# Transformer block: PSUM operands for the statistics and low parts of two normalisations, another way to sum the late tiles, and the square root moved

## What was changed

- In variance and factor the small columns (sum, sum of squares, variance, root, intermediate products) are kept in the first 16 columns of the half's row bank in PSUM, and the order of the operations differs a little; the mean stays in st[:, 7], and the factor goes to st[:, 6].
- h for the low parts that VectorE makes is written to a PSUM bank and not to hh, and read from there. The square of tile 7 and its addition also go by PSUM.
- late_parts adds X of the late tiles, before their product, to the running sum, a full tile at a time, ahead of the first late tile. late_sum then adds the gated product straight from its bank, and no longer reads the finished X.
- On ScalarE the root of half 0 stands ahead of a panel split.
- TensorE waits for sum_half where it waited for z_half, before it reuses a bank.

```diff
             def root(h):
                 act.wait_ge(var_done, 2 * L + h)
-                act.activation(st[:, 4, 2 * h:2 * h + 2], st[:, 3, 2 * h:2 * h + 2], ACT.Sqrt).then_inc(std_done, 1)
+                act.activation(psum[:, ROW_BANK[L][h], 10:12], psum[:, ROW_BANK[L][h], 8:10],
+                               ACT.Sqrt).then_inc(std_done, 1)
...
             def make(h, m):
                 act.wait_ge(xhat_done, 8 + 16 * (L - 1) + 8 * h + m + 1)
-                act.activation(hh[:, m, part(h)], X[:, m, part(h)], ACT.Identity,
+                to = psum[:, LOW_BANK[L], 0:HALF] if m in LOW_DVE[h] else hh[:, m, part(h)]
+                act.activation(to, X[:, m, part(h)], ACT.Identity,
                                bias=mod[:, 1, m:m + 1], scale=mod[:, 0, m:m + 1]).then_inc(h_made, 1)
...
                 for i in range(late):
                     square_half(L, i, 0)
-                split_before(p0 - 1)
                 root(0)
                 if L == 2:
                     square_half(2, 0, 1)
+                split_before(p0 - 1)
                 split_before(p0)
...
+            def late_parts(L):
+
+                for i, m in enumerate(LATE[L]):
+                    dve.wait_ge(x_scaled, 8 * (L - 1) + m + 1)
+                    dve.wait_ge(s_added, S0[L] + LATE[L][0] - 1 + i)
+                    dve.tensor_tensor(scr[:, 0, :], scr[:, 0, :], X[:, m, :], ALU.add).then_inc(s_added, 1)
...
             def late_sum(L, i, h):
...
-                dve.tensor_tensor(scr[:, 0, part(h)], scr[:, 0, part(h)], X[:, LATE[L][i], part(h)],
-                                  ALU.add).then_inc(sum_half, 1)
+                m = LATE[L][i]
+                dve.scalar_tensor_tensor(scr[:, 0, part(h)], psum[:, late_bank(L, i, h), part(h)], mod[:, 4, m:m + 1],
+                                         scr[:, 0, part(h)], ALU.mult, ALU.add).then_inc(sum_half, 1)
...
             def variance(L, h):
                 ts = slice(2 * h, 2 * h + 2)
+                stats = psum[:, ROW_BANK[L][h], 0:16]
                 dve.wait_ge(stats_ready, 2 * (L - 1) + h + 1)
-                link(dve.tensor_reduce(st[:, 0:2, ts],
+                dve.wait_ge(q_half, ZH0[L] + len(LATE[L]) * (h + 1))
+                link(dve.tensor_reduce(stats[:, 0:4].rearrange("p (i t) -> p i t", i=2),
                                        bank(SUM_BANK).rearrange("p (i t c) -> p i t c", i=2, c=P), AX.X, ALU.add))
-                link(dve.scalar_tensor_tensor(st[:, 2, ts], st[:, 0, ts], D ** -2.0, st[:, 0, ts], ALU.mult, ALU.mult))
-                link(dve.scalar_tensor_tensor(st[:, 3, ts], st[:, 1, ts], 1.0 / D, st[:, 2, ts], ALU.mult, ALU.subtract))
-                dve.tensor_scalar(st[:, 3, ts], st[:, 3, ts], 0.0, EPS, ALU.max, ALU.add).then_inc(var_done, 1)
-                dve.tensor_scalar(st[:, 7, ts], st[:, 0, ts], 1.0 / D, None, ALU.mult)
+                link(dve.tensor_scalar(st[:, 7, ts], stats[:, 0:2], 1.0 / D, None, ALU.mult))
+                link(dve.scalar_tensor_tensor(st[:, 2, ts], stats[:, 0:2], 1.0 / D, st[:, 7, ts], ALU.mult, ALU.mult))
+                link(dve.scalar_tensor_tensor(stats[:, 6:8], stats[:, 2:4], 1.0 / D, st[:, 2, ts],
+                                              ALU.mult, ALU.subtract))
+                dve.tensor_scalar(stats[:, 8:10], stats[:, 6:8], 0.0, EPS, ALU.max, ALU.add).then_inc(var_done, 1)
 
             def factor(L, h):
                 ts = slice(2 * h, 2 * h + 2)
+                stats = psum[:, ROW_BANK[L][h], 0:16]
                 dve.wait_ge(std_done, 2 * L + h)
-                link(dve.reciprocal(st[:, 5, ts], st[:, 4, ts]))
-                link(dve.tensor_tensor(st[:, 6, ts], st[:, 5, ts], st[:, 5, ts], ALU.mult))
-                link(dve.tensor_tensor(st[:, 6, ts], st[:, 6, ts], st[:, 3, ts], ALU.mult))
-
-                dve.scalar_tensor_tensor(st[:, 5, ts], st[:, 6, ts], 3.0, st[:, 5, ts], ALU.subtract,
+                link(dve.reciprocal(st[:, 5, ts], stats[:, 10:12]))
+                link(dve.tensor_tensor(stats[:, 12:14], stats[:, 8:10], st[:, 5, ts], ALU.mult))
+                link(dve.tensor_tensor(stats[:, 14:16], stats[:, 12:14], st[:, 5, ts], ALU.mult))
+
+                dve.scalar_tensor_tensor(st[:, 6, ts], stats[:, 14:16], 3.0, st[:, 5, ts], ALU.subtract,
                                          ALU.mult).then_inc(stats_small, 1)
...
             def low(L, h, k):
                 dve.wait_ge(h_hi_done, 8 + 16 * (L - 1) + 8 * h + k + 1)
-                dve.tensor_tensor(h_lo[:, k, part(h)], hh[:, k, part(h)], h_hi[:, k, part(h)].bitcast(F32),
+                src = psum[:, SUM_BANK if k == 0 and h == 0 else LOW_BANK[L], 0:HALF]
+                dve.tensor_tensor(h_lo[:, k, part(h)], src, h_hi[:, k, part(h)].bitcast(F32),
                                   ALU.subtract).then_inc(h_low_dve, 1)
 
             def norm_halves(L):
                 last = len(LATE[L]) - 1
+                late_parts(L)
                 if L == 2:
                     late_tile(2, 0, 0)
```

More of the change, by code:

```diff
@@ L104 @@
 ROW_BANK = {1: [7, 5], 2: [7, 1]}
+LOW_BANK = {1: 4, 2: 0}
 SUMS_AT, ROWS_AT = (4, 1), (13, 5)
@@ L110 @@
 ZH0 = {1: 0, 2: 2}
-S0 = {1: 0, 2: 6, 3: 10}
+S0 = {1: 0, 2: 7, 3: 14}
+QA0 = {1: 0, 2: 6, 3: 10}
 Q0 = {1: 4, 2: 11, 3: 16}
@@ L705, in last_norm @@
                     ins.then_inc(last_turned, 1)
-                pe.wait_ge(q_added, S0[3] + 6)
+                pe.wait_ge(q_added, QA0[3] + 6)
                 columns(2 * TT, scr[:, 1, :]).then_inc(stats_ready, 1)
@@ L740, in rows @@
                         ins = pe.transpose(psum[:, ROW_BANK[L][h], to:to + P],
-                                           st[:, (7, 5)[i], 2 * h + t:2 * h + t + 1].broadcast_to([P, P]), ident[:, :])
+                                           st[:, (7, 6)[i], 2 * h + t:2 * h + t + 1].broadcast_to([P, P]), ident[:, :])
                 ins.then_inc(rows_ready, 1)
@@ L1114, in _ @@
                     else:
-                        pe.wait_ge(z_half, ZH0[2] + 3 * h + i - 1)
+                        pe.wait_ge(sum_half, ZH0[2] + 3 * h + i - 1)
                     if h == 0:
@@ L1160, in square @@
                 if m >= 2:
-                    act.wait_ge(q_added, S0[L] + max(m - 2, 1))
+                    act.wait_ge(q_added, QA0[L] + max(m - 2, 1))
                 act.activation(scr[:, 2 + m % 2, :], X[:, m, :], ACT.Square).then_inc(sq_done, 1)
@@ L1217, in square_half @@
                 act.wait_ge(z_half, n + 1)
[L1218 to L1222, removed]
+                if m < KT - 1:
+                    act.wait_ge(q_added, QA0[L] + m - 2)
+                to = psum[:, ROW_BANK[L][h], 0:HALF] if m == KT - 1 else scr[:, 2 + m % 2, part(h)]
+                act.activation(to, X[:, m, part(h)], ACT.Square).then_inc(sq_half, 1)
             def norm_halves(L):
@@ L1238, in make @@
                     act.wait_ge(xhat_done, 8 + 16 * (L - 1) + 8 * h + m + 1)
-                    act.activation(hh[:, m, part(h)], X[:, m, part(h)], ACT.Identity,
+                    to = psum[:, LOW_BANK[L], 0:HALF] if m in LOW_DVE[h] else hh[:, m, part(h)]
+                    act.activation(to, X[:, m, part(h)], ACT.Identity,
                                    bias=mod[:, 1, m:m + 1], scale=mod[:, 0, m:m + 1]).then_inc(h_made, 1)
                     act.wait_ge(h_made, 7 + 14 * (L - 1) + 7 * h + m)
-                    act.activation(h_hi[:, m, part(h)], hh[:, m, part(h)], ACT.Copy).then_inc(h_hi_done, 1)
+                    act.activation(h_hi[:, m, part(h)], to, ACT.Copy).then_inc(h_hi_done, 1)
                 for i in range(late):
                     square_half(L, i, 0)
-                split_before(p0 - 1)
                 root(0)
@@ L1284, in last_norm @@
                 act.wait_ge(last_turned, 1)
-                act.wait_ge(q_added, S0[3] + 6)
+                act.wait_ge(q_added, QA0[3] + 6)
                 act.activation(scr[:, 3, :], bank(5), ACT.Square).then_inc(sq_done, 1)
@@ L1512, in squares @@
                 if m > 1:
-                    dve.wait_ge(q_added, S0[L] + m - 1)
+                    dve.wait_ge(q_added, QA0[L] + m - 1)
                 a = scr[:, 2, :] if m == 1 else scr[:, 1, :]
@@ L1576, in norm, with late_bank @@
                                              ALU.mult).then_inc(stats_small, 1)
+            def late_bank(L, i, h):
+                return 5 - h if L == 1 else (LATE[L][i] + h) % 2
+            def late_parts(L):
[3 more added lines that the diff above has]
+                    dve.tensor_tensor(scr[:, 0, :], scr[:, 0, :], X[:, m, :], ALU.add).then_inc(s_added, 1)
             def late_tile(L, i, h):
@@ L1580, in late_tile @@
                 m = late[i]
-                b = 5 - h if L == 1 else (m + h) % 2
                 if h == 0:
@@ L1585, in late_tile @@
                     dve.wait_ge(panels_used, (0, B_MIX, B_FFN2)[L] - len(late) + i + 1)
-                dve.wait_ge(x_scaled, 8 * (L - 1) + m + 1)
```

(31 more changed lines are left out.)

## What the kernel has to compute

```python
x = layer_norm(x, ln_in_g, ln_in_b)
ada = (silu(c) @ w_ada + b_ada).reshape(..., 3, 3, D)        # mod(i, j) = ada[:, i, j]
h = x * (1.0 + mod(0, 1)) + mod(0, 0)
x = layer_norm(ALPHA * x + 0.5 * mod(0, 2) * swiglu(h, ffn1_w_in, ffn1_w_out), ln1_g, ln1_b)
h = x * (1.0 + mod(1, 1)) + mod(1, 0)
x = layer_norm(ALPHA * x + mod(1, 2) * token_mixer(h, ...), ln2_g, ln2_b)
h = x * (1.0 + mod(2, 1)) + mod(2, 0)
x = layer_norm(ALPHA * x + 0.5 * mod(2, 2) * swiglu(h, ffn2_w_in, ffn2_w_out), ln3_g, ln3_b)
```

## Baseline

| | |
|---|---|
| median of three runs | 1152.12 us |
| the profiled execution | 1151.4 us |
| its span in the trace | 1149.6 us |
| PE busy | 1114.8 us (97%) |
| VectorE (DVE) busy | 523.4 us (46%) |
| ScalarE (ACT) busy | 407.4 us (35%) |
| GpSimd (POOL) busy | 530.1 us (46%) |

### Profiler output for the unedited kernel

How to read it: one execution, slowest core, us unless ns; L and a number is a source line. 1 busy time by engine, 2 the same in 40 slices (tenths; PEclk the granted TensorE clock), 3 DMA queues, 4 the chain that set the end, 5 groups by cost and what they waited for, 6 DMA issues and landing times.

```text
span 1149.6 us, 15415 instructions
## 1 busy us (share of the span) xinstructions
PE 1114.8 (97%) x5596; PEld 909.3 (79%) x5596; DVE 523.4 (46%) x876; ACT 407.4 (35%) x641; POOL 530.1 (46%) x274
## 2 busy tenths in 40 slices
PE   7999999999999899999999999989999999999997
PEld 4788888888888887775478888879888888888886
DVE  5578765312121567357837775784422221111113
ACT  4452323223222273257712322337422222232222
POOL 1435554444444353458725543545545444444440
PEclk9999999999999999899999999999999999999999
DMA  9455545323233262110036554313433332233321
GB/s 374 158 189 206 193 167 178 102 89 99 86 101 90 85 231 75 64 58 17 19 103 234 178 185 148 123 57 104 139 137 115 109 128 91 87 91 95 101 67 74
DMA packets 52372, 142.13 MB, mean 124 GB/s; under 512 B 5728, under 2 KB 11872, under 8 KB 51040
## 3 DMA queue, kind: packets, MB, share of 16 engines
q1 hardware_dynamic: 51312, 136.25, 35.7%
q10 hardware_dynamic: 1008, 5.17, 1.2%
HBM read 139.31 MB, written 2.10 MB: 123 GB/s over the span
## 4 chain that ended last, share of the span: by engine, by line
PE 77%; issue 10%; DVE 5%; POOL 5%; ACT 2%; DMA 0%; ACTq 0%; POOLq 0%; DVEq 0%
PE psum L612 24%; PE psum L614 24%; PE psum L613 24%; POOL w_lo L535 4%; POOL Pr L570 1%; ACT Pr L1420 1%; PE psum L1023 1%; PE psum L907 1%; PE psum L972 1%; PE psum L942 1%; PE psum L629 0%; DVE X L1634 0%; DVE h_lo L1646 0%; PE psum L643 0%; DVE st L1617 0%
## 5 line engine op out<-in xcount | busy, mean ns | idle before, releaser
L535 POOL TENSOR_TENSOR w_lo<-raw,w_hi 128x1024 fp32r<-128x1024 f32 x184 | 453.4, 2468 | 539.4 <-ACT w_hi L1142 539.0
L612 PE MATMUL psum<-h_hi,w_hi 128*128 128x512 f32 (+1 forms) x1016 | 385.6, 380 | 5.7 <-DVE h_lo L1646 5.5
L614 PE MATMUL psum<-h_hi,w_lo 128*128 128x512 f32 (+1 forms) x1016 | 382.7, 377 | 0.0
L613 PE MATMUL psum<-h_lo,w_hi 128*128 128x512 f32 (+1 forms) x1016 | 382.6, 377 | 0.0
L1142 ACT ACTIVATE w_hi<-raw 128x1024 fp32r<-128x1024 f32 x184 | 192.9, 1052 | 161.0 <-PE psum L614 109.6
L612 PEld LDWEIGHTS psum<-h_hi,w_hi 128*128 128x128 f32 x1016 | 192.0, 189 | 43.9 <-DVE h_lo L1646 6.6
L614 PEld LDWEIGHTS psum<-h_hi,w_lo 128*128 128x128 f32 x1016 | 192.0, 189 | 35.1
L613 PEld LDWEIGHTS psum<-h_lo,w_hi 128*128 128x128 f32 x1016 | 192.1, 189 | 34.2
L1728 DVE SCALAR_TENSOR_TENSOR acc<-ada_raw,cact,acc 128x512 f32<-128x512 f32 x98 | 139.2, 1454 | 16.9 <-DMA ada_raw<-in_ada_w 16.6
L612 PE MATMUL psum<-act_hi,w_hi 128*128 128x512 f32 (+1 forms) x374 | 142.1, 380 | 0.9 <-issue 0.9
L613 PE MATMUL psum<-act_lo,w_hi 128*128 128x512 f32 (+1 forms) x374 | 141.5, 378 | 0.0
(11 more groups left out here) (235 smaller groups left out, 1010.6 us busy)
## 6 DMA issues: line engine op xcount, KB each, us to landing
raw<-in_ffn_in SPq DMA_DIRECT2D x82, 512.0 KB, 3.2
ada_raw<-in_ada_w SPq DMA_DIRECT2D x112, 256.0 KB, 3.5
raw<-in_ffn_out SPq DMA_DIRECT2D x32, 448.0 KB, 3.3
raw<-in_mix_w SPq DMA_DIRECT2D x27, 512.0 KB, 3.3
ada_first<-in_ada SPq DMA_DIRECT2D x8, 1024.0 KB, 11.7
raw<-in_ffn_out SPq DMA_DIRECT2D x16, 512.0 KB, 3.5
raw<-in_branch_w SPq DMA_DIRECT2D x8, 512.0 KB, 3.7
raw<-in_mixout_w SPq DMA_DIRECT2D x8, 512.0 KB, 3.3
```

Of the source, the lines that this page charges most:

```text
L535: gp.tensor_tensor(w_lo[:, slot, :], raw[:, slot % 2, :], w_hi[:, slot, :].bitcast(F32), ALU.subtract).then_inc(split_done, 1)
L612: pe.matmul(o_, w_hi[:, wslot, ws], xh, start=first, stop=False)
L613: pe.matmul(o_, w_hi[:, wslot, ws], xl, start=False, stop=False)
L614: return pe.matmul(o_, w_lo[:, wslot, ws], xh, start=False, stop=last)
```

## Expected

TensorE was taken to bound the kernel. Of 13.4 us to be had, less 2.6 us given back, 10.8 us was the best case and 10.1 us was taken: 1152.1 - 10.1 = 1142.0 us, range 1138.5 to 1146.5.

## On the chip

Faster: a run takes 1.0% less time than it did.

The changed kernel takes 1140.02 us (median of four runs, 1139.34 to 1140.98), against 1152.31 us for the kernel before beside it: a ratio of 0.9896, 95% interval 0.9879 to 0.9913. The spans of the two profiled executions, 1149.6 and 1137.3 us, also differ by 12.3 us.

The account below looks back on a forecast made before the run.

Parts of the forecast that it names:

- 10.0 us of waits: TensorE's waits inside the two inner normalisations: 3.8 us for factor rows, 5.5 us for VectorE's low parts, some 0.7 us for sums.
- 3.4 us of slow clock: After two of TensorE's gaps in the normalisations, 4 us each at a granted clock of 0.57, expected to go with the gaps.
- 2.6 us given back: New costs taken off the 13.4 us: 1.3 us for full additions, 0.8 us for sums, 0.5 us for DMA issues.
- 0.7 us of shorter gaps: Part of the 10.8 us best case expected to stay as shorter TensorE gaps, so that 10.1 us was taken.
- two parts of one gain in half 0: PSUM operands free VectorE, and the root leaves its place behind a 1.05 us panel copy: factor ready before TensorE reaches the rows.
- three full additions: Second normalisation, ahead of the first late tile: 0.69 us each, second and third held by GpSimd; TensorE waits about 1.3 us.
- the sums of half 1: VectorE's own work was expected to leave TensorE waiting about 0.8 us on the second half's sums.
- ScalarE's DMA issues: Five DMA issues on ScalarE in the first normalisation were expected to cost about 0.5 us.
- The low parts: Low parts made by VectorE, 5.5 us of TensorE's waits: with a PSUM operand the 2 us holds on them would go.

## Afterwards

### Why the prediction was right, and where a step of it missed

**The main cause.** VectorE stood still while GpSimd made the low part of a weight panel (about 2.4 us), when its own small addition, product, subtraction or scaling had all operands in SBUF, and TensorE waited for what VectorE made. The change gives these operations a PSUM operand, and the kernel became 12.3 us faster, 10.2 us of them in two stretches around the normalisations: one from the first late half tile to the first product of the mixer's compression of keys, one from VectorE's last full tile in the mixer to the modulation in the second feed-forward stage. The proof is one product of two columns, placed inside the same subtraction: 2.12 us with the statistics put back into SBUF and the root put back behind the panel copy, 0.17 us with only the root put back. The whole kernel took 1148.57 us in the first case (8.7 us more than the changed kernel in those two stretches) and 1140.88 us in the second (no more than the changed kernel there). And with nothing but GpSimd delayed in the kernel before, the product took 0.16 us and the kernel 1145.67 us instead of 1150.45 us. The Trainium skill, "SBUF — State Buffer", section "Who interferes with whom", says that a VectorE instruction with two SBUF inputs contends with a GpSimd instruction that reads SBUF, and that one with at most one SBUF input, outside the 2-port modes, does not; the traces agree, 2.12 against 0.17 us.

**The sum.** The prediction counted 10.0 us of waits and 3.4 us of slow clock to be had, and took 10.1 us of them. TensorE's waits in the two normalisations fell from 10.0 to 3.3 us (0.5 + 0.2 in the first, 1.7 + 0.5 + 0.4 in the second), and no slow stretch was left there: 6.7 + 3.4 = 10.1 us. The two stretches around the normalisations became 10.2 us shorter. So the main mechanism was right, and the sum with it, the latter in part by luck: 2.6 us given back and 0.7 us of shorter gaps were forecast and 3.3 us of waits are left, but single terms were 0.3 and 0.4 us off and cancel. The other 2.1 us of the 12.3 lie elsewhere, 0.2 us ahead of the first normalisation, 0.8 us in the mixer and 1.1 us at the end of the kernel. No instruction changed there that would explain them, the prediction had no term for them, and what made them stays open. They are the 2.0 us by which the forecast was off. The slow clock is not the reason in the mixer: it cost 3.4 us there in both profiles.

**The step that missed.** The prediction took the PSUM operands and the earlier root as two parts of one gain in half 0. They are two ways around the same hold, and either is enough there: with the root early the factor of the first normalisation is done 0.25 us before GpSimd begins. Putting back only the root cost nothing in the two stretches (and TensorE did not wait for the rows); putting back only the statistics cost 4.5 us, 2.9 us of further waits for low parts, which came later behind half 1's statistics, and 1.6 us of slow clock; putting back both cost 8.7 us. So the root is worth 4.2 us where the statistics are in SBUF and nothing where they are in PSUM.

**What was given back.** The prediction put 1.3 us on the three full additions ahead of the late tiles in the second normalisation. They were held by GpSimd, as it said, and cost TensorE 1.7 us (the three took 4.29 us and not 3 x 0.69):

```profile
739.23 4.29 DVE L1591 TENSOR_TENSOR scr<-scr,X 128x512 f32<-128x512 f32 x3
```

```profile
739.61 2.56 POOL L539 TENSOR_TENSOR w_lo<-raw,w_hi 128x1024 fp32r<-128x1024 f32 x1 [2.39 <-ACT w_hi L1146]
```

It put 0.8 us on the sums of half 1, which cost 0.5 us, and 0.5 us on ScalarE's DMA issues, which cost 0.5 us (the wait was gone in the profile with only the root put back, where the last issue took 0.46 us and not 1.31 us). With the late tiles added to the sum from the finished X again, as before, the kernel took 1140.72 us: 1.0 us was won in the second normalisation and 1.3 us lost in the first, so this part of the change is about neutral.

**The low parts.** That they too had been held was right: read from SBUF again two of them took 1.77 and 1.79 us instead of 0.42 us in the first normalisation, and the kernel took 1143.91 us, 3.8 us more in the two stretches. The two costs, 8.7 us for statistics and root and 3.8 us for the low parts, add up to more than the 10.2 us of the whole. So they overlap; no run put all of them back together, and by how much stays open.

**The clock.** The slow stretches fell away with the gaps, as predicted. Before, TensorE twice ran 4 us at a mean granted clock of 0.57, a mixture of its two levels of 1.2 and 2.4 GHz, after waits of 1.9 and 1.7 us; in the changed kernel both normalisations run at 1.00 although one wait of 1.7 us is left. With only the statistics in SBUF, a wait of 1.7 us in the second normalisation was followed by the slow clock again, which cost 1.6 us. So a gap of that length brings the slow clock in one place and not in another, and the 3.4 us were a likely gain, not a sure one.

### What to carry to other kernels

Where VectorE makes small things that TensorE waits for, look in the timeline for operations that take 2 us instead of 0.16 us, and at what GpSimd does in that time: if it works on SBUF, give the VectorE operation a PSUM operand (a scaling with one input too, as source or as target), or move one of the two engines' instructions by a microsecond. When two parts of a change protect the same operation, undo each alone and both together, as the single runs otherwise mislead: here they put the root at nothing and the statistics at 4.5 us, where both together carry 8.7 us. An addition moved "ahead, where there is time" has to be looked at against GpSimd as well: here three of them cost more than they saved in that place.

### What the runs showed that had not been expected

- An operation with one input is held as well: TENSOR_SCALAR on 128x2, SBUF to SBUF, took 2.39 us in half 1 beside GpSimd's subtraction of a panel; from a PSUM source, beside GpSimd's subtraction of 128x256, it took 0.16 us. Its larger form, h of tile 0 in the second normalisation, took 1.26 us into SBUF and 0.55 us into PSUM, both beside GpSimd, against 0.41 us into SBUF without GpSimd. The Trainium skill, "SBUF — State Buffer", section "Who interferes with whom", names `tensor_scalar` among the operations that can enter a 2-port mode and then contend with GpSimd; the trace agrees.
- One small operation was not held though all its operands were in SBUF: the reciprocal on 128x2 took its plain 0.17 us in the kernel before, begun at 391.08 us, 0.05 us behind the start of GpSimd's subtraction. It was so in all four such places (both normalisations of the kernel before, and of the kernel with statistics and root put back), and the product right behind it was held each time.
- The same kernel varies with the granted clock. The kernel before took 1145.29 us in an execution with a mean clock of 0.998 and 1153.46 us in one with 0.990. In the profiles a slow stretch near 468 to 484 us in the mixer comes and goes whatever was changed: it cost 3.4 us in the kernel before and in the changed kernel, 5.1 us with only the root put back, and nothing with the low parts put back. With its cost taken off (windows of 2 us), the mixer took 291.7 to 292.5 us in all eight profiles, against 292.1 to 297.2 us as measured. So differences of 1 to 2 us are better read in the stretch concerned than in the whole time.
- ScalarE's five DMA issues in the first normalisation took 2.4 us together in the kernel before and 3.3 us in the changed one, which reaches them about 7 us earlier. The last one alone took from 0.46 to 1.80 us over the profiles. What lengthens them wasn't tried.
